# State space stage: where the first five units of the output projection stand among TensorE's instructions

## What was changed

`FILL` goes from 4 to 5. Units 0 and 1 of tile 0 move from step 7 into step 6, ahead of the state's product and of the wait for `y_done`; units 2 and 3 of tile 0 move from behind the last step into step 7, between the state's product and the products within the chunk; behind the last step only unit 4 of tile 0 is left, and then units 0 to 4 (before: 0 to 3) of tile 1. `y_back(NU - 1)` stays behind these, and units 5 to 15 (before: 4 to 15) follow it. The first wait for `z_done` is lower for tile 0.

```diff
-            FILL = 4
+            FILL = 5
 
             def mixer_output(k, t):
 
                 pe.wait_ge(yt_done, 2 * (k // 4) + t + 1)
                 if k == 0:
-                    pe.wait_ge(z_done, NU)
+                    pe.wait_ge(z_done, NU if t else NU - NT)
...
                 if u + 2 < NU:
                     z_step(u + 2)
+                if u == NU - 2:
+                    for k in range(2):
+                        mixer_output(k, 0)
                 if t == 0:
...
                 if u == NU - 1:
-                    for k in range(FILL // 2):
+                    for k in range(2, 4):
                         mixer_output(k, 0)
                 if u >= 1:
                     pe.wait_ge(y_done, u)
...
                 last.then_inc(yd_mm, 1)
                 if u >= 1:
                     y_back(u - 1)
-            for k in range(FILL // 2, FILL):
-                mixer_output(k, 0)
+            mixer_output(4, 0)
 
             for k in range(FILL):
                 mixer_output(k, 1)
```

## The program it belongs to

```python
def mamba2_mixer(x, w_in, conv_w, conv_b, dt_bias, a_log, d_skip, norm_g, w_out):
    ...
    y = ssd_chunked(xs, dt, a, bm, cm) + d_skip[:, None] * xs
    y = y.reshape(bsz, s, SSM_D_INNER) * jax.nn.silu(z)
    yg = y.astype(jnp.float32).reshape(bsz, s, SSM_N_GROUPS, -1)
    yg = yg * lax.rsqrt(jnp.mean(jnp.square(yg), axis=-1, keepdims=True) + LN_EPS)
    y = (yg.reshape(bsz, s, SSM_D_INNER) * norm_g).astype(x.dtype)
    return y @ w_out
```

## The kernel as it stood

| what | us |
|---|---|
| median of 3 runs | 1346.64 |
| the profiled execution's own time | 1346.33 |
| its span in the trace | 1344.6 |
| TensorE matmul busy | 1293.4 (96%) |
| VectorE busy | 1061.3 (79%) |
| ScalarE busy | 907.7 (68%) |
| the chain that ended last, TensorE's share | 87% |

### Profiler output for the unedited kernel

How to read it: one execution, slowest core, us unless ns; L and a number is a source line. 1 busy time by engine, 2 the same in 40 slices (tenths; PEclk the granted TensorE clock), 3 DMA queues, 4 the chain that set the end, 5 groups by cost and what they waited for, 6 DMA issues and landing times.

```text
span 1344.6 us, 19760 instructions
## 1 busy us (share of the span) xinstructions
PE 1293.4 (96%) x6123; PEld 1046.2 (78%) x6123; DVE 1061.3 (79%) x1420; ACT 907.7 (68%) x1268; POOL 65.3 (5%) x97
## 2 busy tenths in 40 slices
PE   7999899999998999899999999999999999999996
PEld 6997777788886864678888888888888888888884
DVE  6986875555556154699999999999999998998998
ACT  6668843444443351478888878888878888888784
POOL 4000101000000000100000000000000000000000
PEclk9999999999999999899999999999999999999999
DMA  9654343565544134599999999999999999999992
GB/s 352 235 175 151 117 177 135 188 219 188 187 148 147 34 141 130 204 375 383 340 397 379 340 406 372 351 404 364 348 408 359 367 388 351 385 380 340 411 384 97
DMA packets 104910, 378.46 MB, mean 281 GB/s; under 512 B 12176, under 2 KB 12432, under 8 KB 104224
## 3 DMA queue, kind: packets, MB, share of 16 engines
q1 hardware_dynamic: 101664, 366.30, 73.5%
q0 software_dynamic: 3200, 11.57, 3.2%
HBM read 369.93 MB, written 7.90 MB: 281 GB/s over the span
## 4 chain that ended last, share of the span: by engine, by line
PE 87%; DVE 6%; ACT 3%; issue 2%; DMA 1%; POOL 1%; POOLq 0%; SPq 0%; DVEq 0%; ACTq 0%
PE ps L562 26%; PE ps L564 26%; PE ps L563 25%; PE ps L549 3%; PE ps L930 2%; PE ps L994 2%; DVE w_lo L1374 1%; ACT w_hi L1053 1%; DMA raw<-w_xbc_dram 1%; ACT work L1112 1%; DVE h_lo L1565 1%; PE ps L962 1%; DVE bn L1539 0%; POOL pow_out_t L479 0%; DVE h_tok L1537 0%
## 5 line engine op out<-in xcount | busy, mean ns | idle before, releaser
L1796 DVE TENSOR_TENSOR w_lo<-raw,w_hi 128x1024 fp32r<-128x1024 f32 x528 | 634.9, 1222 | 61.3 <-ACT w_hi L1304 48.5
L1304 ACT ACTIVATE w_hi<-raw 128x1024 fp32r<-128x1024 f32 x528 | 555.5, 1060 | 101.9 <-PE ps L564 97.8
L562 PE MATMUL ps<-w_hi,h_hi 128*128 128x512 f32 (+1 forms) x976 | 392.0, 402 | 6.9 <-DVE h_lo L1565 4.5
L564 PE MATMUL ps<-w_hi,h_lo 128*128 128x512 f32 (+1 forms) x976 | 381.8, 391 | 0.0
L563 PE MATMUL ps<-w_lo,h_hi 128*128 128x512 f32 (+1 forms) x976 | 379.8, 389 | 0.0
L562 PEld LDWEIGHTS ps<-w_hi,h_hi 128*128 128x128 f32 x976 | 184.2, 189 | 42.8 <-DVE h_lo L1565 3.8
L564 PEld LDWEIGHTS ps<-w_hi,h_lo 128*128 128x128 f32 x976 | 183.8, 188 | 39.9
L563 PEld LDWEIGHTS ps<-w_lo,h_hi 128*128 128x128 f32 x976 | 184.7, 189 | 35.2
L562 PE MATMUL ps<-w_hi,hid_hi 128*128 128x512 f32 x440 | 175.7, 399 | 3.4 <-DVE hid_lo L1590 1.5
L1053 ACT ACTIVATE w_hi<-raw 128x1024 fp32r<-128x1024 f32 (+1 forms) x134 | 137.9, 1041 | 59.2 <-PE ps L564 52.6
L563 PE MATMUL ps<-w_lo,hid_hi 128*128 128x512 f32 x440 | 174.0, 396 | 0.0
(11 more groups left out here) (294 smaller groups left out, 1193.1 us busy)
## 6 DMA issues: line engine op xcount, KB each, us to landing
raw<-w_moe_gu_dram SPq DMA_DIRECT2D x356, 512.0 KB, 5.5
raw<-w_moe_dn_dram SPq DMA_DIRECT2D x176, 512.0 KB, 5.7
raw<-w_ffn_gu_dram SPq DMA_DIRECT2D x44, 512.0 KB, 4.6
raw<-w_xbc_dram SPq DMA_DIRECT2D x24, 512.0 KB, 9.6
raw<-w_ffn_dn_dram SPq DMA_DIRECT2D x22, 512.0 KB, 4.7
raw<-w_z_dram SPq DMA_DIRECT2D x16, 512.0 KB, 3.4
raw<-w_out_dram SPq DMA_DIRECT2D x16, 512.0 KB, 4.7
ln_gb<-ln_gb_dram SPq DMA_DIRECT2D x4, 1024.0 KB, 8.0
```

The source lines that it names most:

```text
L562: mm(outp, a[0], b[0], start=first, stop=False)
L564: return mm(outp, a[1], b[0], start=False, stop=last)
L1304: A(w_hi[:, (S_MOE + r) % NPART, :], unit(R_MOE + r), ACT.Copy).then_inc(hi_done, 1)
L1796: TT(w_lo[:, (S_MOE + r) % NPART, :], unit(R_MOE + r), w_hi[:, (S_MOE + r) % NPART, :].bitcast(F32), ALU.subtract)\
```

## On the chip

The edit cost 1.0% of the run time.

The changed kernel takes 1360.59 us (median of 4 runs, 1360.08 to 1361.88) against 1346.39 us before (4 runs, 1345.62 to 1347.6): the ratio is 1.010, 95% interval 1.0088 to 1.0112. It is slower by 14 us. The profiled execution spans 1358.5 us against 1344.6.

The account below looks back on a forecast made before the run. VectorE and ScalarE pace the scan's steps, and TensorE pays where it arrives early. A 6.6 us loss at full clock gives 1353 us; half clock adds 3 to 8 us: 1358.5 us predicted, range 1352.5 to 1364 us.

Parts of the forecast that it names:

- Three waits for low parts: TensorE idle in steps 6 and 7 and behind them, ahead of units 3, 4 and 5: 3.5 to 5 us each.
- The cost of the order at full clock: Scan stage: TensorE's waits in program order start unit 5 at 196.7 instead of 190.04, losing 6.6 us: 1353 us.
- Half clock behind the waits: Products, transposes and first units behind the three idle stretches take up to twice as long: 3 to 8 us more.
- the first loss: Ahead of step 7's products: TensorE waits 5 us for unit 3's low part; products start at 177.2 or later, not 174.96.
- The gain: Step 6, ahead of the state product: units 0 and 1 fill TensorE's 2.21 us idle gap, which had brought half clock.
- the case for a faster kernel: Units 3 and 4's low parts come in time, leaving only the saved half-clock stretch, some 5 us: 1342 us; chance faster 0.03.
- Nothing is given back behind the stage: Behind the scan stage everything waits on TensorE, so none of the stage's loss is recovered.
- the 12 us of the forecast: Whole kernel: 6.6 us for the order plus 3 to 8 us of half clock, predicted as 1358.5 us.

## Review

### Why the prediction held in its sum, and where its steps missed

**The main cause.** TensorE works in program order, VectorE makes the low part of each weight unit that TensorE needs, and the change put tile 0's unit 4 ahead of tile 1's units, the work that could have run while unit 4's low part was made. The change made the kernel 14.2 us slower (1360.59 against 1346.39). With unit 4 alone put back behind the last transposes, it took 1349.63 us (the kernel before, run beside it, 1347.08), so 11 of the 14 us hang on where unit 4 stands. With unit 4 put only behind tile 1's units, still ahead of the last transposes, it took 1353.41 us. Giving VectorE an order that makes the low parts a step earlier, with TensorE's program left as changed, took the whole loss away: 1346.8 us. So the loss is waiting for low parts and what follows from it, not the early products as such; about 6 of the 14 us are the half clock that follows.

**Three waits for low parts, ahead of units 3, 4 and 5, forecast at 3.5 to 5 us each.** They measured 4.90, 4.27 and 3.62 us; TensorE's waits for low parts in this stretch rose from 0.8 to 12.8 us. The reason given holds too: unit 3's low part, paced by ScalarE's and VectorE's own chains, came no earlier for an earlier TensorE; and unit 4's came 5.0 us after the end of the products that its own step waits for (181.74 to 186.73), as the trace before had shown. The Trainium skill says in "PSUM — Partial Sum Buffer", section "Engine vs sequencer instructions", that matrix products start and complete in program order. The trace agrees: the operands of step 7's products were ready at 172.2 us, and the products ran at 178.23, behind unit 3.

**The cost of the order at full clock, forecast at 6.6 us.** Products of constants, put into the three waits and ahead of step 6's transposes of y, kept the granted clock at 1.00. With them the stage, from the transposes of x in step 6 to the constant products behind the projection, was 7.0 us longer than before (as that kernel ran, with its own stretch of half clock), and the kernel took 1354.61 us, 0.52% over the kernel before. The forecast holds place by place too. Counted from the transposes of x in step 6, it had step 7's products at 17.1 us, the end of the wait for unit 4 at 24.0, the last transposes at 32.4 and unit 5 at 36.6 us; this run has 17.2, 24.2, 32.7 and 36.9 us.

**Half clock behind the waits, forecast at 3 to 8 us more.** The same run gives 6.0 us (1360.59 less 1354.61; 5.8 us in the stage). The course of it was not quite as forecast: not every idle stretch brought a fall of its own. The clock fell during the first wait, at about 173 us, stayed at 0.50 through the second to about 190, and was at half again behind the third (0.66 on the mean from 200 to 205 us). The Trainium skill says in "TensorE: Matmul & The Clock Gate", section "What's actually happening": "the default state is throttled, and activity releases the throttle". The trace agrees: products of constants, whose results nobody reads, were enough to hold 1.00 in every stretch of 5 us from 165 to 210 us.

**What the prediction weighed wrongly: unit 3.** It led with the wait for unit 3 as the first loss. That wait is nearly free by itself: with unit 3 waiting (3.46 us, to the same place in the step) and unit 4 put back, the kernel lost 0.14% (0.04 to 0.24), no more than with units 0 and 1 moved and nothing else (0.13%). Taken one after the other, moving units 0 and 1 made the stage 2.7 us longer, moving units 2 and 3 another 0.8, and moving unit 4 the last 9.3 us, 12.8 in all. TensorE idles ahead of unit 3, but units 2 and 3 no longer have to be done behind the scan, which is how I read it. The wait becomes costly through unit 4, which hangs on the delayed step 7 and blocks the units that would have covered it.

**The gain, too, was priced too high.** Filling the gap of 2.21 us in step 6 with units 0 and 1 was called the gain, and the half-clock stretch that it would save was put at some 5 us. With these two units alone moved, the kernel was 0.13% slower: they had been the filler of step 7, where TensorE now idled 2.36 us, and its half-clock stretch only moved. The same step makes the case for a faster kernel too optimistic: with the low parts in time, 1342 us was named, and 1346.8 us was measured. In that run TensorE still idled 1.93 and 1.14 us ahead of transposes of y, and its clock was at 0.50 from 170 to 173 us; the new order on VectorE also brought the stage 1.0 us later.

**Nothing is given back behind the stage, as forecast.** The delay was 12.4 us at the end of the projection, beside the 12 us of the forecast, and 13.9 us at the end of the kernel. The 1.5 us between the two arose at the end of the feed-forward stage, in a stretch partly at half clock that no step of the prediction names.

### What to carry to other kernels

Before a product is moved ahead on an engine that works in program order, ask for each of its operands when the producer makes it, and whether that producer itself waits for something that now stands behind the product: here unit 4's low part waited for a step that unit 3 delayed. Filler is worth what it covers: a unit that is taken from behind a wait leaves that wait bare, and the place that a move empties is to be read from the trace like the place that it fills. When both orders must change, change the producer's first; that alone made the same product order cost nothing here (1346.8 us against 1347.08 before).

### What the runs showed of the hardware beyond that

Filler of the wrong size gives nothing back: a float32 product of 128x256 shows as two matmul records and takes 0.44 us at full clock (9.23 us for 42 records). With 52 such products in the three waits the kernel took 1363.5 us, with 30 (four of them ahead of the transposes) 1354.61, with none 1360.59.

The clock differs between equal stretches. With TensorE's program the same, the changed kernel idled 1.94 us ahead of step 6's transposes of y and kept 1.00 until about 173 us, while the kernel with VectorE's low parts one step earlier idled 1.93 us there and ran at 0.50 from 170 to 173 us. At the end of the feed-forward stage the kernel before and the changed one both idle 0.93 us ahead of the same product; TensorE's timelines, before and then after:

```profile
420.23 0.50 PE L562 MATMUL ps<-w_hi,hid_hi 128*128 128x512 f32 x1 [0.93 <-DVE hid_lo L1590]
```

```profile
432.67 0.75 PE L562 MATMUL ps<-w_hi,hid_hi 128*128 128x512 f32 x1 [0.93 <-DVE hid_lo L1592]
```

And the stretches around them, busy time of TensorE with its granted clock:

```profile
420.00:425.00 5.00, 3.94 (x20) 1.00 0.44 116
```

```profile
432.50:437.50 5.00, 4.83 (x16) 0.66 0.44 113
```

The same instructions ran at full clock in one and partly at half clock in the other, which made the transposes behind them 1.5 us later (14.0 us behind the kernel before, where the feed-forward stage had run 12.4 us behind). From the feed-forward stage's last unit to the first expert's the profiled executions drifted by -1.8 to +1.3 us against the kernel before, with the same instructions; one or two microseconds between two single profiles therefore say little about the change. Why the clock differed there was not tried.
